# Order of the first loads and of the first projection tile in an eight-core transformer-layer kernel

### What does this kernel compute?

```python
m = jax.nn.silu(cvec) @ mod_w + mod_b          # [1024] @ [1024, 6144]: 12 pieces of 512 columns
shift1, scale1, gate1, shift2, scale2, gate2 = split(m, 6)
h = rmsnorm(x, g_pre_mix) * (1.0 + scale1) + shift1
z = h @ w_in
q, k, v, lx, lg = split(z)
attn = latent_attention(rope_2d(q), rope_2d(k), v, ctx_k, ctx_v, sink)
xc = centred_conv(lx, conv_w, conv_b)          # feeds the gates and the scan
```

### What does the change do?

Four edits of order. GpSimd waits for the first half of x instead of the second before it issues the modulation pieces. SyncE waits until w_lx has landed before it issues the rope tables, and so all that is behind them in its queue. TensorE waits for nine of the sixteen evictions before the first lx tile, and for all of them before the second. The PSUM banks of the uses before attention are turned by two, so that the first lx tile has a bank that is free by then.

```diff
-BANK = {use: k % 8 for k, use in enumerate(PRE)}
+BANK = {use: (k + 2) % 8 for k, use in enumerate(PRE)}
@@ tensor_program
-            pe.wait_ge(a_hTa, 8)
-            pe.wait_ge(a_hTd, 8)
+            pe.wait_ge(a_hTa, 4)
+            pe.wait_ge(a_hTd, 5)
             pe.wait_ge(d_wlx, 16)
             for n in range(4):
+                if n == 1:
+                    pe.wait_ge(a_hTa, 8)
+                    pe.wait_ge(a_hTd, 8)
                 pe_lx(pe, n // 2, n % 2)
@@ gpsimd_program
-            pool.wait_ge(d_xa[1], 16)
+            pool.wait_ge(d_xa[0], 16)
             for n in range(4):
                 pool_modw(pool, n)
@@ sync_program
             sp.dma_start(out=sinks[:], in_=sink_d).then_inc(d_sinks, 16)
+            sp.wait_ge(d_wlx, 16)
             sp.dma_start(out=ropeC, in_=ropec_d).then_inc(d_rope, 16)
             sp.dma_start(out=ropeS, in_=ropes_d).then_inc(d_rope, 16)
             sp_mbr(sp, 4)
```

### What did one profiled run look like?

One profiled execution on the slowest core, in us unless ns is written; L12 is line 12 of the kernel. 1 busy time (PEld: TensorE's weight loads), 2 busy tenths in 40 slices (PEclk: granted clock), 3 DMA queues, 4 the chain that ended last, 5 costly groups with the idle time before them and its releaser, 6 DMA issues.

```text
span 493.5 us, 6799 instructions; the slowest of 8 cores (488.7 to 493.5 us)
## 1 busy us (share of the span) xinstructions
PE 397.8 (81%) x2315; PEld 197.2 (40%) x2315; DVE 219.3 (44%) x304; ACT 214.1 (43%) x404; POOL 80.5 (16%) x76
## 2 busy tenths in 40 slices
PE   0231599988657587686988999999998999999995
PEld 0221547333224243343453644444443444444442
DVE  0320429997865863833877533334442101222222
ACT  4720323865877969743875433333331110011111
POOL 0240017795405121040001001010000000000000
PEclk9975599999859658659999999999999999999999
DMA  7999999800699995432999900999902022222121
GB/s 183 315 154 171 163 194 170 182 1 2 102 167 178 239 198 101 86 59 48 298 198 220 184 21 0 157 161 166 195 6 85 1 85 86 86 86 83 47 84 43
DMA packets 14097, 61.76 MB, mean 125 GB/s; under 512 B 2384, under 2 KB 4976, under 8 KB 9456
## 3 DMA queue, kind: packets, MB, share of 16 engines
q0 software_dynamic: 5728, 35.88, 44.0%
q1 hardware_dynamic: 8336, 25.45, 15.8%
HBM read 87.75 MB, written 9.45 MB: 197 GB/s over the span
## 4 chain that ended last, share of the span: by engine, by line
PE 67%; DMA 10%; ACT 9%; issue 6%; DVE 4%; POOL 3%; SPq 0%; ACTq 0%; DVEq 0%; POOLq 0%
PE ps L531 22%; PE ps L516 22%; DMA XB<-mod_w_p 6%; PE ps L319 6%; DMA RF<-x_p 3%; PE ps L394 3%; PE ps L357 2%; PE ps L363 1%; PE ps L377 1%; PE ps L435 1%; ACT RF L542 1%; PE ps L275 1%; ACT XB L569 1%; PE ps L314 1%; PE ps L347 1%
## 5 line engine op out<-in xcount | busy, mean ns | idle before, releaser
L531 PE MATMUL ps<-XB,XA 128*128 128x512 bf16 x512 | 110.7, 379 | 1.9 <-DVE XA L908 1.9
L531 PEld LDWEIGHTS ps<-XB,XA 128*128 128x128 bf16 x512 | 50.0, 98 | 62.5 <-issue 2.4
L908 DVE TENSOR_TENSOR XA<-STG 128x512 bf16<-128x512 f32 x64 | 44.2, 692 | 64.5 <-ACT STG L691 64.5
L691 ACT ACTIVATE STG<-ps 128x512 f32<-128x512 f32 x64 | 38.1, 598 | 69.5 <-PE ps L516 68.7
L516 PE MATMUL ps<-RC,RD 128*128 128x512 bf16 x256 | 55.6, 379 | 0.0
L319 PE MATMUL ps<-RC,XA 128*128 128x512 bf16 x208 | 46.1, 379 | 4.7 <-ACT XB L643 1.8
L918 DVE SCALAR_TENSOR_TENSOR STG<-ps,stat,RF 128x1024 f32<-128x1024 f32 x7 | 9.0, 1284 | 83.5 <-ACT stat L715 83.5
L711 ACT ACTIVATE STG<-ps 128x1024 bf16<-128x1024 f32 x7 | 7.2, 1025 | 87.9 <-PE ps L531 87.9
L357 PE MATMUL ps<-XA,XB 64*128 64x512 bf16 x76 | 19.3, 502 | 24.1 <-ACT RF L542 15.4
L516 PEld LDWEIGHTS ps<-RC,RD 128*128 128x128 bf16 x256 | 25.1, 98 | 30.2
L319 PEld LDWEIGHTS ps<-RC,XA 128*128 128x128 bf16 x208 | 20.0, 98 | 29.3 <-issue 6.3
(11 more groups left out here) (184 smaller groups left out, 595.8 us busy)
## 6 DMA issues: line engine op xcount, KB each, us to landing
XB<-w_down_p POOLq DMA_DIRECT2D x8, 1024.0 KB, 22.2
XB<-mod_w_p POOLq DMA_DIRECT2D x6, 1024.0 KB, 20.9
XA<-mod_w_p POOLq DMA_DIRECT2D x5, 1024.0 KB, 19.6
RD<-w_up_p POOLq DMA_DIRECT2D x4, 1024.0 KB, 18.0
STG<-x_scratch SPq DMA_DIRECT2D x8, 512.0 KB, 3.3
y<-STG SPq DMA_DIRECT2D x7, 512.0 KB, 2.6
STG<-x_p SPq DMA_DIRECT2D x1, 2048.0 KB, 11.1
RF<-x_p SPq DMA_DIRECT2D x1, 2048.0 KB, 17.2
```

The source lines that it names most:

```text
L531: ins = pe.matmul(PS[t % 4][:, hf * 512:(hf + 1) * 512], lhsT=actT[:, c, t * 128:(t + 1) * 128], rhs=wdn[:, c, hf * 512:(hf + 1) * 512], s ...
L691: act.activation(out=RL[n % 4], in_=bank(n % 4 if n < 12 else n % 8), func=AF.Relu).then_inc(f_relu, 1)
L908: dve.tensor_tensor(out=actT[:, c, th * 512:th * 512 + 512], in0=rl, in1=rl, op=ALU.mult).then_inc(f_act, 1)
```

### What were the times without the change?

| what | value |
|---|---|
| time, median of 3 runs | 495.0 us (494.99 to 495.5) |
| span of the profiled execution (core 7, the slowest) | 493.5 us |
| spans of the eight cores | 488.7 to 493.5 us |
| busy share of the span: PE, DVE, ACT, POOL | 81%, 44%, 43%, 16% |
| chain that ended last: PE, DMA, ACT, issue, DVE, POOL | 67%, 10%, 9%, 6%, 4%, 3% |
| of its DMA part: modulation pieces into XB, x into RF | 6%, 3% of the span |
| issue of x (second half), rope_c, rope_s, second bias row | 3.41, 4.35, 5.61, 6.80 us |
| issue of w_lx, w_kv, w_q, gvec rows | 23.84, 24.36, 24.89, 62.66 us |
| first edge fix and first rope shuffle on VectorE | 68.19, 72.69 us |

### What was predicted before the run?

The prediction took DMA to bound the kernel where the change acts, with TensorE waiting for the modulation pieces. lx would end 6.7 us earlier, part given back to w_q and the rope tables: 495.0 - 4.2 = 490.8 us, range 488.6 to 494.2.

### Faster or slower?

About level: a run takes 0.42% more time than it did.

The changed kernel takes 498.0 us against 495.5 us (medians of 20 runs each); the ratio is 1.0042, 95% interval 1.0026 to 1.0058. It is slower.

The account below looks back on a forecast made before the run.

Parts of the forecast that it names:

- The last piece 5.5 us earlier, near 47.6: Modulation pieces TensorE waits for: with fewer bytes ahead, the last lands near 47.6 us instead of 53.1.
- 4.6 us for 1.5 MB taken out of the way: Loads ahead of the pieces: rope tables and bias rows, 1.5 MB, cost the pieces 4.6 us.
- 1 us of start-up: Issue of the modulation pieces: at 14.1 instead of 21.2 us, it hides about 1 us of start-up.
- lx near 57.0 and w_q near 66: TensorE before q/k: lx ends at 64, w_q lands near 66, a 2 us wait; q/k starts 4.7 us earlier.
- The tables near 69, leaving about 4 us: Rope tables beside weights: landing 15 us after 54.3, near 69; VectorE's first rope tile was at 72.7, about 4 us gain.
- the sum took off 4.2: Whole kernel: the forecast time, 495.0 - 4.2 = 490.8 us.
- It carries: Chain of waits behind the rope start: no DMA of weight up to the TensorE-bound MLP, so the gain reaches the end.
- The way to the other side: Rope tables land only near 75 us, VectorE's chain starts 2.5 us later, 497.5 us; slower by over 0.2% given 0.07.

Follow-up runs that it names:

- the tables put back: Changed kernel, but SyncE issues the rope tables where it did before, without waiting for w_lx; ratio 1.0043, 497.5 us.
- the gvec rows held as well: Changed kernel with the rope tables issued where they were before and the gvec rows held until w_q has landed; ratio 1.0008, 495.9 us.

### Why was the prediction wrong?

The prediction said 490.8 us, faster; measured were 498.0 us against 495.5, ratio 1.0042. The main cause is that the rope tables now land after everything else that the first rope tile needs: 70.3 us in the mean of the cores, where lx starts at 55.5 and w_q lands at 63.4. Moving their wait alone from w_lx to the fourth piece, with all the rest of the change kept, gave a ratio of 0.9951 (0.9932 to 0.9970); delaying them alone in the kernel before gave 1.0102.

- **The last piece 5.5 us earlier, near 47.6: the number is right, its terms are not.** Measured on the slowest core 47.26 against 53.16, in the mean 4.3 us earlier. The reason given was 4.6 us for 1.5 MB taken out of the way plus 1 us of start-up. With the tables late but the pieces issued after all of x, the last matmul on them came at 51.5 us in the mean, against 51.7 before; with the pieces early but the tables in their old place, at 51.5 as well. Both together gave 47.4. The tables had been filling the time from the first piece's issue until its bytes flowed, 1.4 to 3.2 us by core: with them gone the engines' share on the slowest core was 0.01 and 0.12 in the two windows from 20 to 24 us. So neither edit has a price of its own.
- **lx near 57.0 and w_q near 66: right within 2 us.** lx started at 56.30, w_q landed at 64.5 and made TensorE wait 1.26 us.
- **The tables near 69, leaving about 4 us: this is the step that failed.** The tables were given 15 us, as the gvec rows had taken 15.3 us beside weights. The second took 17.8 us and landed at 71.6. That is 2.6 us of the 3.7 between 69 and the first shuffle at 72.7 (the sum took off 4.2, more than its own figures give), and the shuffle moved from 72.69 to 72.10, 0.6 us. And the comparison was with the slowest core alone. The other seven made their first shuffle at 68.3 to 71.8 us before the change, so that tables at 69 had little to give them either; in the mean the first shuffle moved from 70.3 to 70.8, the wrong way.
- **A late load beside the weight queue.** The Trainium skill's page "DMA: Bandwidth & Descriptors", section "Issuing engines are not separate DMA queues", says that transfers started by different engines run on the same 16 DMA engines and interleave. The trace agrees: the second table landed at 23.3 us in the mean beside x alone, and at 43.6 with the pieces issued beside it. In the changed kernel the tables were issued 36 us behind w_q and landed 7 us behind it.
- **"It carries", the gain at the first shuffle reaching the end whole: wrong.** The first edge fix, done at 68.2 us before, was named and its delay by tables at 69 put at nothing. The edge fix and two convolution taps of GpSimd, 1.2 us each, had been done ahead of the first rope tile and now queued behind the tables' wait: 44.0 us instead of 43.0 from the first shuffle to the first attention matmul, and 43.1 with those waits moved.
- **TensorE's clock at the start of attention, no term of the sum.** It fell on four of eight cores, none before: on the slowest core granted 0.57 from 116 to 120 us, and 1.65 us lost up to the first modulation product, 0.8 us in the mean of the cores. It does not belong to late tables: with the tables issued behind the fourth piece, 0.49% faster than before, the same stretch was as long on five cores, and that kernel's MLP still began 1.8 us earlier than in the kernel before. What sets it, and how much of it reaches the end, stays open.
- **The way to the other side was named with the right mechanism** (tables landing behind, VectorE's chain starting late, 497.5 us) and given too little weight. That its number lay near the 498.0 us measured is luck: it had the tables at 75 us, and they came at 71.6; the rest was work behind the tables' wait and what followed. Where the tables did land at 74.8 us in the mean, delayed alone, the time was 500.9 us.

From the tables to the time, in means of one profiled execution each: first shuffle +0.5 us, the stretch to attention +1.0, together +1.5 at the first attention matmul; +2.6 at the first MLP matmul (258.7 to 261.4 us), and +2.6 in the spans; the time rose by 2.1 us (0.42% of 495.5). So what is lost behind the first attention matmul is lost before the MLP, and was not isolated by a run. Nor was it settled whether the turned banks and the early lx tile cost anything: without them the ratio was 1.0016 (0.9995 to 1.0037).

### What carries over to other kernels?

Where the DMA engines are full from the start until a consumer begins, a new order of its loads can't bring it forward by more than the last of them allows: here the last landed at 67.3 us before the change and at 65.6 in the best order found, and the first shuffle moved from 70.3 to 68.4. Before moving a load back, list all that the consumer needs and ask which will then be last; here the change cost 0.42% with the tables behind w_lx, and gained 0.49% with them behind the last piece, one load earlier. And keep work that doesn't read a load out from behind the wait for it: 0.9 us here up to attention. Compare a new landing time with the need on every core, since seven of eight were earlier than the slowest.

### What did the runs show of the hardware?

- From the issue of the first converting transfer on GpSimd's queue until the DMA engines were busy with it took 1.4 to 3.2 us, by core, read in windows of a quarter us in the kernel where the tables alone were late. On its slowest core: issued at 20.98, DMA share 0.01 from 20 to 22 us and 0.12 from 22 to 24 us, full after that. The Trainium skill's page "DMA: Bandwidth & Descriptors", section "Anatomy of one DMA — SWDGE (gpsimd) path", puts the fixed cost of a transfer at about 2 us and most of it at the completion end; in this trace about that much or more is lost at the start on three of eight cores, and the measurement decides.
- With the tables put back, 5.03 us of idle time ahead of the first q/k tile was followed by a granted clock of 0.50, and ten matmuls took 4.42 us, 0.44 us each. With the tables issued behind the fourth piece, forty matmuls at the same place took 10.33 us after 4.42 us of idle time, but 8.79 us, 0.22 us each, after 3.44 us on one core and 11.58 us after 3.17 us on another. So the idle time alone does not tell whether the clock falls.
- Two kernels whose first shuffle came at nearly the same mean time (71.1 with the tables put back, 70.7 with the gvec rows held as well) had ratios of 1.0043 and 1.0008, with intervals that just overlap; on the latest core the shuffle came at 73.5 and 71.5 us.
